# The down projections of two gated MLPs with seven block products instead of eight

**Profile.** One profiled execution on the slowest core, in us unless ns is written; L12 is line 12 of the kernel. 1 busy time (PEld: TensorE's weight loads), 2 busy tenths in 40 slices (PEclk: granted clock), 3 DMA queues, 4 the chain that ended last, 5 costly groups with the idle time before them and its releaser, 6 DMA issues.

```text
span 2021.2 us, 24656 instructions
## 1 busy us (share of the span) xinstructions
PE 1997.7 (99%) x9316; PEld 1648.4 (82%) x9316; DVE 1236.8 (61%) x1701; ACT 914.8 (45%) x1411; POOL 341.3 (17%) x238
## 2 busy tenths in 40 slices
PE   8999999999999999999999999999999999999999
PEld 8988667887888888888888888888788888888887
DVE  5288885599767777534535245449877777753433
ACT  6234666645555555333335623344554555532321
POOL 0022101252232232000102000224322222200000
PEclk9999999999999999999999999999999999999999
DMA  5121000512522322444444211142253233244445
GB/s 175 28 45 31 28 17 17 161 46 80 178 73 84 94 70 74 169 141 142 150 141 120 68 42 32 53 146 63 68 172 94 68 89 92 79 151 149 140 143 175
DMA packets 193647, 196.50 MB, mean 97 GB/s; under 512 B 32768, under 2 KB 147968, under 8 KB 193536
## 3 DMA queue, kind: packets, MB, share of 16 engines
q1 hardware_dynamic: 193392, 194.81, 31.0%
q10 hardware_dynamic: 144, 0.21, 0.0%
HBM read 159.33 MB, written 35.65 MB: 96 GB/s over the span
## 4 chain that ended last, share of the span: by engine, by line
PE 83%; issue 12%; DVE 4%; ACT 1%; POOL 0%; POOLq 0%; ACTq 0%; DVEq 0%
PE bank L797 21%; PE bank L799 21%; PE bank L798 21%; PE bank L553 4%; PE bank L555 4%; PE bank L554 4%; PE bank L655 1%; PE bank L657 1%; PE bank L656 1%; PE bank L738 1%; DVE bl L1466 1%; PE bank L719 1%; PE bank L706 1%; PE bank L935 1%; PE bank L708 0%
## 5 line engine op out<-in xcount | busy, mean ns | idle before, releaser
L797 PE MATMUL bank<-bh,spl 128*128 128x512 f32 x1064 | 415.0, 390 | 4.5 <-DVE spl L1466 4.3
L799 PE MATMUL bank<-bh,spl 128*128 128x512 f32 x1064 | 414.0, 389 | 0.0
L798 PE MATMUL bank<-bl,spl 128*128 128x512 f32 x1064 | 414.0, 389 | 0.0
L797 PE MATMUL bank<-hid_h,down_h 128*128 128x512 f32 x704 | 273.9, 389 | 0.0
L798 PE MATMUL bank<-hid_l,down_h 128*128 128x512 f32 x704 | 273.9, 389 | 0.0
L799 PE MATMUL bank<-hid_h,down_l 128*128 128x512 f32 x704 | 273.9, 389 | 0.0
L1466 DVE TENSOR_TENSOR hid_l<-hid_w,hid_h 128x1024 fp32r<-128x1024 f32 x88 | 107.8, 1225 | 269.5 <-ACT hid_h L1349 269.5
L797 PEld LDWEIGHTS bank<-bh,spl 128*128 128x128 f32 x1064 | 199.7, 188 | 49.9 <-issue 6.7
L799 PEld LDWEIGHTS bank<-bh,spl 128*128 128x128 f32 x1064 | 199.7, 188 | 41.4
L798 PEld LDWEIGHTS bank<-bl,spl 128*128 128x128 f32 x1064 | 199.7, 188 | 41.4
L1349 ACT ACTIVATE hid_h<-hid_w 128x1024 fp32r<-128x1024 f32 x88 | 93.2, 1059 | 297.8 <-DMA down_w<-w_down 297.8
(11 more groups left out here) (225 smaller groups left out, 3718.6 us busy)
## 6 DMA issues: line engine op xcount, KB each, us to landing
raw<-w_up SPq DMA_DIRECT2D x88, 512.0 KB, 5.5
hid_w<-hidden_kept SPq DMA_DIRECT2D x88, 512.0 KB, 3.5
hidden_kept<-hidden SPq DMA_DIRECT2D x88, 256.0 KB, 2.3
down_w<-w_down SPq DMA_DIRECT2D x88, 256.0 KB, 3.8
x_kept<-x SPq DMA_DIRECT2D x16, 512.0 KB, 6.4
x<-x_kept SPq DMA_DIRECT2D x16, 512.0 KB, 8.8
gws<-w_in SPq DMA_DIRECT2D x32, 256.0 KB, 3.1
qws<-w_qkv SPq DMA_DIRECT2D x24, 256.0 KB, 3.8
```

The costliest lines, as they stand in the source:

```text
L797: mm(out, wh, ah, start=first, stop=False, skip_group_check=True)
L798: mm(out, wh, al, start=False, stop=False, skip_group_check=True)
L799: return mm(out, wl, ah, start=False, stop=last, skip_group_check=True)
```

**Timings so far.**

- time, median of 3 runs (lowest, highest): 2021.86 us (2021.57, 2022.32)
- profiled execution, span: 2021.2 us
- TensorE busy, of the span: 1997.7 us, 99%
- VectorE, ScalarE, GpSimd busy: 1236.8, 914.8, 341.3 us
- share of TensorE in the chain that ended last: 83%
- DMA, mean over the span: 97 GB/s
- stage 822 to 1047 us (down projection, layer 0): TensorE, VectorE, ScalarE, GpSimd: 225.00, 99.58, 77.76, 8.97 us
- same stage: TensorE clock granted, DMA: 1.00, 146 GB/s

**Reference program.**

```python
def conv_gated_ffn(h, w_up, conv_w, conv_b, w_down):
    a = h @ w_up
    a = lax.conv_general_dilated(a, ...) + conv_b      # depthwise, width 3
    gate, val = jnp.split(a, 2, axis=-1)
    return (jax.nn.silu(gate) * val) @ w_down

def trunk(x, ...):
    for i in range(DEPTH):                             # 2 layers: attention, then a chunked gMLP
        x = x + mixer(i, x)
        x = x + conv_gated_ffn(rmsnorm(x, ffn_norm_g[i]), ffn_w_up[i], ffn_conv_w[i], ffn_conv_b[i], ffn_w_down[i])
    return x

# run on two batches of 512 tokens, x_prompt and x_sample, with the same weights
# D_MODEL = 1024, D_FF = 2816, float32
```

**Modification.** Hidden tiles are taken in pairs (k = 2p, 2p + 1; 11 pairs). With the two halves of the outputs, the two tiles of a pair and the two batches, a pair is a 2 x 2 by 2 x 2 block product. It is done with seven products in the Strassen-Winograd form, all blocks of 512 columns. Four sweeps run over the 11 pairs. Each of the first three makes two products by turns, one into banks 4 to 7 (`ACC`) and one into banks 0 to 3 (`SIDE`), the fourth makes one. Between sweeps the banks are added to x, and some of them go on accumulating. The gated tiles of a layer are read back once and stay in SBUF. The sums of weight blocks and of hidden blocks are taken by GpSimd (77 per layer), one more per pair by VectorE; one sum of weights goes through HBM to the third sweep. A step is one product of one pair: 12 matmuls, a weight block and a hidden block to split.

```diff
-NSWEEP = 2
-NTILE = NSWEEP * FT
-GROUPS = tuple((4 * w + m, s) for w in range(NSWEEP) for s in range(NS) for m in range(4))
+NPAIR = FT // 2
+SW1, SW2, SW3, SW4 = range(4)
+ACC, SIDE = 1, 0
+STEPS = tuple(e for w in range(4) for e in sweep_order(w))
+STEP = {e: n for n, e in enumerate(STEPS)}
+DRING = 4
+TARGET = tuple((m, s) for half, s in ((0, 1), (0, 1), (1, 0), (0, 0), (1, 0), (0, 0), (1, 1))
+               for m in range(4 * half, 4 * half + 4))
+NFILL = 3 * NPAIR
+NW = 3
...
+            q1, _ = place("hid_one" + n, [P, NPAIR, 2, S], F32, d_at)
+            t4, _ = place("hid_four" + n, [P, NPAIR, 2, S], F32R, d_at)
+            q2 = [place(f"hid_two{n}{k}", [P, 2, S], F32, a)[0] for k, a in enumerate(q2_at)]
+            t2 = [place(f"hid_sum{n}{q}", [P, S], F32, t2_at + 2 * q * KB)[0] for q in range(3)]
+            dw = [place(f"down_w{n}{q}", [P, 4, S], F32, a)[0]
+                  for q, a in enumerate((r_at + 26 * KB, w1_at, d_at + 56 * KB))]
+            ring = [place(f"down_ring{n}{q}", [P, 4, S], F32R, u_at + 8 * q * KB)[0] for q in range(DRING)]
...
+            def fill(layer, f):                       # SyncE: weights of one pair in sweeps 1 to 3
...
+                    w, k = (f - NW) // NPAIR, (f - NW) % NPAIR
+                    sp.wait_ge(d_lo, 2 * (layer * NSTEP + max(STEP[w, SIDE, k], STEP[w, ACC, k]) + 1))
...
-                tile_load(layer, 2)
-                tile_load(layer, 3)
+                fill(layer, 1)
+                fill(layer, 2)
+                for p in range(4, NPAIR - 1):
+                    hidden_pair(layer, 1, p)
+                for p in range(4):
+                    hidden_pair(layer, 0, p)
+                fill(layer, 3)
                 store(layer, NUP - 1)
-                for n in range(4, NTILE):
-                    tile_load(layer, n)
+                hidden_pair(layer, 1, NPAIR - 1)
+                for p in range(4, NPAIR):
+                    hidden_pair(layer, 0, p)
+                    if p < NPAIR - 1:
+                        fill(layer, p)
...
-            def down_tile(layer, n, groups):
-                w, k, m = n // FT, n % FT, ffn_mem[layer]["tile"][n % 4]
-                pe.wait_ge(d_lo, (layer * NTILE + n) * 2 + 2)
-                for g in groups:
-                    i, s = g % 4, g // 4
-                    last = triple(bank[:, g], m["wh"][:, i * P:(i + 1) * P], m["wl"][:, i * P:(i + 1) * P],
-                                  m["hh"][:, s], m["hl"][:, s], k == 0, k == FT - 1)
+            def down_step(layer, n):
+                w, part, p = STEPS[n]
+                pe.wait_ge(d_lo, (layer * NSTEP + n) * 2 + 2)
+                for i in range(4):
+                    if p == 0 and w > SW1:
+                        pe.wait_ge(x_add, x0 + 4 * (2 * w - 2 + part - (w == SW4)) + i + 1)
+                    opens = p == 0 and (w == SW1 or (w == SW2 and part == SIDE))
+                    last = triple(bank[:, 4 * part + i], wh[:, i * P:(i + 1) * P], wl[:, i * P:(i + 1) * P], hh, hl,
+                                  opens, p == NPAIR - 1)
...
-                    act.wait_ge(d_ld[n % 4], 32 * (layer * NTILE // 4 + n // 4 + 1))
-                    A(m["hh"][:], m["hw"][:], ACT.Copy).then_inc(d_hi, 1)
-                    A(m["wh"][:], m["ww"][:], ACT.Copy).then_inc(d_hi, 1)
+                    A(wh, src, ACT.Copy).then_inc(d_hi, 1)      # step_hi, each after its load or sum
+                    A(hh, src, ACT.Copy).then_inc(d_hi, 1)
...
-                    lo(m["hl"][:], m["hw"][:], m["hh"][:]).then_inc(d_lo, 1)
-                    lo(m["wl"][:], m["ww"][:], m["wh"][:]).then_inc(d_lo, 1)
+                    lo(wl, src_w, wh).then_inc(d_lo, 1)         # step_lo
+                    lo(hl, src_h, hh).then_inc(d_lo, 1)
+                    if w == SW2 and part == ACC:
+                        dve.wait_ge(t2_sum, layer * NPAIR + p + 1)
+                        V.tensor_tensor(q1[:, p, 1], q1[:, p, 1], mem["t2"][p % 3][:], ALU.subtract) \
+                            .then_inc(t4_sum, 1)
...
-                    for n in range(3, NTILE):
-                        tile_lo(n)
-                        if n == FT + 1:
-                            for i in range(8):
-                                evict(i)
+                    for n in range(3, NSTEP):
+                        if n - 4 in ENDS:
+                            evict(ENDS.index(n - 4))
+                        step_lo(n)
...
+                def t_one_three(p):                             # GpSimd
+                    pool.wait_ge(q2_ld[p], 16 * (layer + 1))
+                    pool.wait_ge(d_lo, 2 * (layer * NSTEP + STEP[SW1, ACC, p] + 1))
+                    G.tensor_tensor(q1[:, p, 0], q2[p][:, 0], q1[:, p, 0], ALU.subtract).then_inc(t_sum, 1)
+                    G.tensor_tensor(q2[p][:, 0], q2[p][:, 1], q2[p][:, 0], ALU.subtract).then_inc(t_sum, 1)
+                def t_two(p):
+                    G.tensor_tensor(t2[p % 3][:], q2[p][:, 1], q1[:, p, 0], ALU.subtract).then_inc(t2_sum, 1)
+                def s_one_two(p):
+                    G.tensor_tensor(stage[:, 0], stage[:, 0], stage[:, 1], ALU.add).then_inc(dw_sum, 1)
+                    G.tensor_tensor(stage[:, 1], stage[:, 0], stage[:, 2], ALU.subtract).then_inc(dw_sum, 1)
+                def s_three_four(p):
+                    G.tensor_tensor(stage[:, 1], stage[:, 0], stage[:, 1], ALU.subtract).then_inc(dw_sum, 1)
+                    G.tensor_tensor(stage[:, 2], stage[:, 2], stage[:, 3], ALU.subtract).then_inc(dw_sum, 1)
+                for p in range(NPAIR - 2):
+                    t_one_three(p)
+                for p in range(NPAIR):
+                    s_one_two(p)
+                    if p < 2:
+                        t_one_three(NPAIR - 2 + p)
+                    t_two(p)
+                for p in range(NPAIR):
+                    s_three_four(p)
```

More of the change, by code:

```diff
@@ L93, with sweep_order, fill_parts, fill_landed @@
 NADD = 4 * PLAIN + 3 * NWIN
-NSWEEP = 2
-NTILE = NSWEEP * FT
-GROUPS = tuple((4 * w + m, s) for w in range(NSWEEP) for s in range(NS) for m in range(4))
+NPAIR = FT // 2
+SW1, SW2, SW3, SW4 = range(4)
+ACC, SIDE = 1, 0
+def sweep_order(w):
+    if w == SW1:
+        head = [(SW1, SIDE, k) for k in range(3)] + [(SW1, ACC, k) for k in range(3)]
+        return head + [(SW1, part, k) for k in range(3, NPAIR) for part in (SIDE, ACC)]
+    if w == SW3:
+        return [(SW3, part, k) for k in range(NPAIR - 1) for part in (SIDE, ACC)] \
+            + [(SW3, ACC, NPAIR - 1), (SW3, SIDE, NPAIR - 1)]
+    if w == SW4:
+        return [(SW4, ACC, k) for k in range(NPAIR)]
+    return [(w, part, k) for k in range(NPAIR) for part in (SIDE, ACC)]
+STEPS = tuple(e for w in range(4) for e in sweep_order(w))
+STEP = {e: n for n, e in enumerate(STEPS)}
+NSTEP = len(STEPS)
+NRING4 = STEP[SW4, ACC, 0]
+DRING = 4
+ENDS = (STEP[SW1, SIDE, NPAIR - 1], STEP[SW1, ACC, NPAIR - 1], STEP[SW2, SIDE, NPAIR - 1],
+        STEP[SW2, ACC, NPAIR - 1], STEP[SW3, ACC, NPAIR - 1], STEP[SW3, SIDE, NPAIR - 1],
+        STEP[SW4, ACC, NPAIR - 1])
+TARGET = tuple((m, s) for half, s in ((0, 1), (0, 1), (1, 0), (0, 0), (1, 0), (0, 0), (1, 1))
+               for m in range(4 * half, 4 * half + 4))
+NADD_X = len(TARGET)
+FINAL = {ms: i for i, ms in enumerate(TARGET)}
+FINAL_BEFORE = {1: 0, 4: 8, 5: 12}
+NEXT = tuple((m, 0) for m in range(KD)) + tuple((m, 1) for m in range(KD))
+SQUARED = tuple((m, 1) for m in range(4)) + tuple((m, 0) for m in range(KD)) + tuple((m, 1) for m in range(4, KD))
+NFILL = 3 * NPAIR
+NW = 3
+def fill_parts(f):
+    return f // NPAIR + 1
+def fill_landed(layer, f):
+    per_layer = sum(fill_parts(g) for g in range(f % NW, NFILL, NW))
+    return 16 * (layer * per_layer + sum(fill_parts(g) for g in range(f % NW, f + 1, NW)))
+def kept_sums(layer, p):
+    q = (NPAIR + p) % NW
+    same = [k for k in range(NPAIR) if (NPAIR + k) % NW == q]
+    return 16 * (layer * len(same) + same.index(p) + 1)
 ADD_C11 = tuple(2 if j == PLAIN else 1 for j in range(NUP))
@@ L208, in build @@
             dg, _ = place("diagonals" + n, [P, NS, NT, P], F32, d_at + 40 * KB)
[L209 to L218, removed]
+            q1, _ = place("hid_one" + n, [P, NPAIR, 2, S], F32, d_at)
+            t4, _ = place("hid_four" + n, [P, NPAIR, 2, S], F32R, d_at)
+            q2_at = [u_at + (32 + 4 * k) * KB for k in range(8)] \
+                + [r_at + a * KB for a in ((0, 4, 8) if layer == 0 else (0, 4, 16))]
+            q2 = [place(f"hid_two{n}{k}", [P, 2, S], F32, a)[0] for k, a in enumerate(q2_at)]
+            t2_at = r_at + (12 if layer == 0 else 20) * KB
+            t2 = [place(f"hid_sum{n}{q}", [P, S], F32, t2_at + 2 * q * KB)[0] for q in range(3)]
+            w1_at = r_at + (18 if layer == 0 else 8) * KB
+            dw = [place(f"down_w{n}{q}", [P, 4, S], F32, a)[0]
+                  for q, a in enumerate((r_at + 26 * KB, w1_at, d_at + 56 * KB))]
```

(177 more changed lines are left out.)

134 lines of the change are left out of this document (84 added, 50 removed).

**Predicted.** The prediction took TensorE to set the pace where the change acts: 2021.9 - 60 for dropped matmuls + 24 of stalls in both layers (10 per layer, and 2 more at the start) = 1986 us, range 1965 to 2004.

**After the run.** The kernel now needs 1.2% less time.

The kernel became faster: 1996.89 us median of 4 runs (1993.72 to 2000.52) where the kernel before, beside it, took 2021.81 (2021.57 to 2022.32). The ratio is 0.9876, 95% interval 0.9864 to 0.9888. That is 24.9 us less, where the matmuls dropped were worth 60; the forecast was 1986, range 1965 to 2004. The runs of the new kernel also spread over 6.8 us, those of before over 0.75.

What follows compares the result with a forecast made beforehand.

Steps and rivals of the forecast that it cites:

- The saving: TensorE in the down projections: one product in eight dropped, 2112 matmuls become 1848, 264 x 0.227 = 60 us less.
- The exclusion: VectorE and GpSimd don't run side by side from SBUF: a 1.29 us sum made a VectorE operation take 1.80.
- The price of the second sweep: Second sweep, per pair: 6.7 us wanted where TensorE asks 5.5; eleven pairs lack 13 us, ring slots hold back some 5.
- The hand-over term: Between sweeps: the evictions add 2 or 3 us, within 10 us of stall per layer.
- The start: Start of the down projection: 2 us more per layer, ten half-megabyte loads standing ahead of the fourth weight pair.
- The third sweep: Third sweep, like the first: a pair wants 4.8 us of TensorE's 5.5, which hardly makes up the lag.
- The slower end that the forecast named: All three sweeps: sum and split exclude each other fully, chain exposed, some 1.6 us more for 66 pairs: 2030 us; slower 0.04.

**Why the prediction was right, and where its sum was wrong.**

The forecast was 1986 us, 60 us saved and 24 of new waits; measured were 1996.89 us, with 33.8 of waits. The main cause of the outcome: 264 matmuls fewer saved 60 us, and 33.8 us came back as waits of TensorE, most of them because GpSimd's sums and VectorE's splits, both with two inputs in SBUF, didn't run side by side. With GpSimd only writing where it had read and summed (two writes of 0.527 us in place of a sum), the kernel took 1973.72 us instead of 1996.89, 23.2 us less, and TensorE's waits, read from the distances between its starts, fell from 33.8 to 11.8 us: 6.7 at the start, 2.7 where the third of the four sweeps begins, 2.4 in the third sweep of layer 0.

**The saving was right.** It was forecast as 264 matmuls at 0.227 us, 60 us. The two spans differ by 26.8 us, and the waits are 33.8: together 60.6. The fourth sweep, which needs no sums, kept its 0.227 us a matmul without a wait.

**The exclusion was right, and it was the main term.** It was read from one pair of rows of the kernel before, a VectorE operation of 1.80 us under a GpSimd sum of 1.29. In the new kernel it holds through whole stretches. Three groups of one execution show it (count, busy us, mean ns; the first two of the whole run; the third, the fourth sweep's hidden splits `hid_four`, of layer 1 alone, where GpSimd had nothing left to do):

```profile
L1643 DVE TENSOR_TENSOR down_ring<-hid_one,down_ring 128x512 fp32r<-128x512 f32 x66 | 81.1, 1228 | 0.0
...
L2302 POOL TENSOR_TENSOR hid_sum<-hid_two,hid_one 128x512 f32<-128x512 f32 x22 | 38.2, 1735 | 0.0
...
L1643 DVE TENSOR_TENSOR hid_four<-hid_one,hid_four 128x512 fp32r<-128x512 f32 x11 | 7.5, 685 | 0.0
```

With both queues full, the two engines took turns, one operation each per 1.70 us; with writes in the place of sums the splits were back at 685 to 700 ns. The Trainium skill, page "SBUF — State Buffer", section "Who interferes with whom", says that a VectorE instruction with two SBUF inputs contends with a GpSimd instruction that reads SBUF, and not with one that only writes it. This case agrees on both halves: splits of up to 1.78 us beside sums, 0.69 to 0.70 beside writes.

**The price of the second sweep was near the mark by the pair, and put in the wrong place.** The forecast had 6.7 us a pair, three sums and five VectorE operations by turns, where TensorE asks 5.5. VectorE's own subtraction comes once a pair; in the second sweep of layer 1 (timeline of the new kernel):

```profile
1868.49 1.78 DVE L2072 TENSOR_TENSOR hid_one<-hid_one,hid_sum 128x512 f32<-128x512 f32 x1
1874.78 1.78 DVE L2072 TENSOR_TENSOR hid_one<-hid_one,hid_sum 128x512 f32<-128x512 f32 x1
1882.18 1.77 DVE L2072 TENSOR_TENSOR hid_one<-hid_one,hid_sum 128x512 f32<-128x512 f32 x1
```

The first round is 6.3 us (three operations at 1.70 and two at 0.60), the second 7.4 (four were held up). But the forecast counted this as 8 us of stall a layer inside the sweep, 16 in its sum, and some 2 a layer at the hand-overs between sweeps, where the banks are added to x. Measured over both layers: 8.5 us inside the second sweep and 15.3 at the two hand-overs. The hand-over term is the one that failed: 4 us in the sum, 15.3 in the trace, of which 2.7 stayed when GpSimd only wrote. The forecast charged the hand-overs with the additions alone, and not with the backlog of splits ahead of them. That 7.5 us too much inside the sweep made up for part of the 11.3 too little at its ends was luck, as far as the sum goes. GpSimd was late already ahead of the second sweep, since its sums of hidden blocks begin only when their loads have landed, 9 us into the stage, and the last of them wait for the last splits of the first sweep. There it ran sum after sum, and VectorE's splits, 1.70 us apart instead of 0.60, pushed the additions to x behind the time at which TensorE wanted the banks. (The kernel puts these additions behind the splits of three further steps in VectorE's queue; no run moved them forward.) With writes instead of sums the additions came 4 us earlier, and the 9.0 us at the first hand-over were gone.

**The halved clock was not in the sum.** After three of the waits, 1.9 to 2.5 us each, TensorE ran seven or eight matmuls at 0.427 us start to start, with the granted clock at 0.50 (1.2 GHz). The two stretches in layer 0 (length, busy us and count of TensorE, its weight loads, VectorE, ScalarE and GpSimd, granted clock, DMA share, GB/s), and TensorE's timeline around the first of them:

```profile
841.00:843.40 2.40, 2.40 (x7) 1.87 (x6) 0.37 (x1) 0.00 (x0) 1.80 (x2) 0.50 1.04 389
888.50:891.50 3.00, 3.00 (x8) 2.31 (x8) 3.00 (x4) 0.33 (x1) 2.92 (x3) 0.50 0.67 246
```

```profile
837.92 0.39 PE L922 MATMUL bank<-down_ring 128*128 128x512 f32 x1
840.22 0.50 PE L920 MATMUL bank<-down_ring 128*128 128x512 f32 x1 [1.91 <-DVE down_ring L1643]
...
842.16 0.63 PE L922 MATMUL bank<-down_ring 128*128 128x512 f32 x1
842.59 0.63 PE L920 MATMUL bank<-down_ring 128*128 128x512 f32 x1
```

The third stretch lies in layer 1, where the clock was 0.50 from 1831.0 to 1833.5 us. These 22 matmuls took 0.2 us more each, 4.4 us, and with the partly slowed ones at the edges about 5 of the 33.8 us. Other waits of the same length were not followed by it (one of 2.5 us in the third sweep of layer 0).

**The start was forecast too small, and with one of its two causes.** 2 us a layer were forecast, for half-megabyte loads that stand ahead of the fourth pair's weights; 3.8 and 2.8 were measured. In layer 0 these weights were sent for at 829.47 us, when their staging buffer came free, and ScalarE could copy them at 836.34. Then their splits ran beside GpSimd's sums (VectorE, same execution):

```profile
837.00 1.50 DVE L1643 TENSOR_TENSOR down_ring<-down_w,down_ring 128x512 fp32r<-128x512 f32 x1 [4.06 <-ACT down_ring L1508]
838.42 1.75 DVE L1643 TENSOR_TENSOR down_ring<-hid_one,down_ring 128x512 fp32r<-128x512 f32 x1
```

TensorE went on at 840.22. With writes in place of the sums this wait all but vanished, but the fifth pair's weights then made TensorE wait 2.4 us, and the start lost as much in all, 6.7 us for 6.6. So, as far as these two traces show, the loads set the size of the loss and the exclusion its place. With the weights ahead of the hidden loads the kernel took 2002.20 us: the wait went to the sixth pair, and GpSimd, whose loads were then sent 11.7 us later, began 8 us later.

**The third sweep was forecast as free and lost 3.4 us in layer 0.** There GpSimd also adds squares for the next norm, and its rounds are 6.9 us apart where TensorE takes 5.5 a pair (timeline of GpSimd):

```profile
974.14 1.28 POOL L2319 TENSOR_TENSOR down_w<-down_w 128x512 f32<-128x512 f32 x1
978.31 1.52 POOL L2232 TENSOR_TENSOR sumsq<-sumsq,squares 128x512 f32<-128x512 f32 x1 [2.89 <-ACT squares L1301]
981.03 1.29 POOL L2319 TENSOR_TENSOR down_w<-down_w 128x512 f32<-128x512 f32 x1
```

By these rows and ScalarE's, the addition waits for a square that ScalarE makes only after its copies, and the first of these waits for GpSimd's sum. Layer 1, without squares, lost nothing there, and with writes in place of the sums layer 0 still lost 2.4 us. No run took the squares out, so this stays a reading of the trace.

**The slower end that the forecast named,** 2030 us, supposed that every sum and split exclude each other at full length in three sweeps, 1.6 us more for each of 66 pairs. It wanted 68 us of waits in all (2030 against 1962) and 33.8 came. In the first and third sweep a pair has two sums, not three, which leaves both engines some room; inside the third sweep of layer 1 nothing was lost.

**What to carry to other kernels.**

Before moving elementwise work to GpSimd, look for rows in which VectorE works from SBUF with two inputs at the same time: here a sum of 512 columns on GpSimd took some 1.1 us from VectorE's queue (operations 1.70 us apart instead of 0.60), where the sum on VectorE itself takes 0.60. As an estimate, add this work of the two engines as if it were one engine's, stage by stage, without VectorE's operations that read a PSUM bank, and look above all at the places where a backlog of one meets a hand-over of the other. With the sums moved to VectorE the whole kernel took 1984.78 us instead of 1996.89, though loads then held up its queue.

**What the runs showed of the hardware that was not expected.**

In the rows ahead of the second sweep the two engines took turns, one operation each, and both rows got longer: 1.61 to 1.78 us for operations that take 0.69 and 1.29 alone, with no idle time shown. Read by their ends, VectorE finished 0.54 us after GpSimd and GpSimd 1.16 us after VectorE, 1.70 us a round. Both turns are a little shorter than the 0.60 and 1.25 us at which such operations follow each other undisturbed, so some 0.15 us of a round still seem to overlap. A wait that is inside a row is not found in the list of waits; a mean of 998 ns instead of 684 is how it shows.

The new kernel's runs spread over 6.8 us, with weights first over 6.0 and with weights first and writes over 6.1, where the kernel before spread over 0.75 in four runs, the writes in place of sums over 2.7 and the sums on VectorE over 3.3. What varies from run to run was not looked into.
